# Reloaded expert rows of a mixture-of-experts layer: added on VectorE, or in PSUM by products with diagonal matrices of gates

### What is the reference?

```python
def moe(x, w_router, router_bias, w_gate, w_up, w_down):
    ...
    gates = (jax.nn.one_hot(e_idx, N_EXPERTS) * w[..., None]).sum(1)
    y = jnp.zeros_like(xt)
    for e in range(N_EXPERTS):
        hid = jax.nn.silu(xt @ w_gate[e]) * (xt @ w_up[e])
        y = y + gates[:, e:e + 1] * (hid @ w_down[e])
    return y.reshape(b, s, d)
...
f = moe(x, ...)
x = layer_norm(ALPHA * x + f, ln_ffn_g[layer], ln_ffn_b[layer])
```

### What does the change do?

`gate_diagonals` writes eight 128x128 diagonal matrices of gates on VectorE, after expert 1. `reloaded(t)` multiplies them with the reloaded rows on TensorE, as the first products of the sum in a tile's two banks; `from_memory` is gone. The waits on the slots and on `y_add` move with it.

```diff
+        gate_diag = at(67, 8 * P).rearrange("p (k t n) -> p k t n", k=2, t=NT)
...
-            a, b = (ring[:, (MOE[l] + p) % SLOTS, :] for p in (48, 49))
+            a, b = (ring[:, (MOE[l] + p) % SLOTS, :] for p in (46, 47))
...
 # late_rows, TensorE
                             ins = mm(ps[bank][:, :], late_tokens[n][:, t * P:(t + 1) * P], y[:, 512 * half:512 * (half + 1)],
-                                     n + p == 0, n + p == 2)
+                                     False, n + p == 2)
...
+                def reloaded(t):
+                    for k in range(2):
+                        if t == 1:
+                            filled(pe, MOE[l] + 48 + k)
+                        for half, bank in enumerate(LATE_BANKS[t]):
+                            mm(ps[bank][:, :], gate_diag[:, k, t, :], slot(MOE[l] + 48 + k, NT)[:, t, 512 * half:512 * (half + 1)],
+                               k == 0, False)
+
+                m.wait(pe, "y_add", 8)
                 m.wait(pe, "y_lo", 2)
                 m.wait(pe, "idx", 4)
-                part(0, 1)
-                part(0, 2)
+                for t in (1, 2):
+                    reloaded(t)
+                    part(0, t)
                 m.wait(pe, "y_lo", 4)
                 for t in range(NT):
                     if t in (0, NT - 1):
+                        reloaded(t)
                         part(0, t)
                     part(1, t)
...
 # moe_norm, ScalarE, layer 0
-                    m.wait(act, "y_add", 8)
+                    m.wait(act, "y_mm", NT)
                     conv_weight_high(1)
...
 # VectorE
-            def from_memory(l, k, t):
-
-                m, n = L[l], NT * k + t
-                m.wait(dve, "x_scaled", t + 1)
-                filled(dve, MOE[l] + 48 + k)
-                if n:
-                    m.wait(dve, "y_add", n)
-                stt(x_tok[:, t, :], slot(MOE[l] + 48 + k, NT)[:, t, :], g01[:, 4 * k + t:4 * k + t + 1], x_tok[:, t, :],
-                    ALU.mult, ALU.add).then_inc(m["y_add"], 1)
+            def gate_diagonals(l):
+
+                for k in range(2):
+                    for t in range(NT):
+                        ts(gate_diag[:, k, t, :], ident[:, :], g01[:, 4 * k + t:4 * k + t + 1], None, ALU.mult)\
+                            .then_inc(L[l]["y_add"], 1)
...
                 late_gates(l)
+                gate_diagonals(l)
                 late_slots(l, 0)
...
                 late_low(l, 0)
-                for t in range(NT):
-                    from_memory(l, 0, t)
                 late_low(l, 1)
-                for t in range(NT):
-                    from_memory(l, 1, t)
+                m.wait(dve, "x_scaled", NT)
...
 # GpSimd, ahead of layer 0's loads of convolution parameters
-                m.wait(pool, "idx_mm", 4)
+                m.wait(pool, "y_mm", NT)
```

More of the change, by code:

```diff
@@ L637, in experts @@
                             sp.dma_start(dst, expert_w(e, which)).then_inc(m["o_w"], 16)
+                    m.wait(sp, "o_yadd", 8)
             experts(0)
@@ L2098, in moe @@
                 with pool.If(n > 0):
-                    m.wait(pool, "y_add", 8)
+                    m.wait(pool, "w_mm", 96)
+                    for k in range(2):
+                        filled(pool, MOE[l] + 48 + k)
                     pool.dma_start(Y[l].rearrange("(p r) (a n) -> p (r a) n", p=P, n=P),
```

### What did one profiled run look like?

One profiled execution on the slowest core, in us unless ns is written; L12 is line 12 of the kernel. 1 busy time (PEld: TensorE's weight loads), 2 busy tenths in 40 slices (PEclk: granted clock), 3 DMA queues, 4 the chain that ended last, 5 costly groups with the idle time before them and its releaser, 6 DMA issues.

```text
span 1271.1 us, 15197 instructions
## 1 busy us (share of the span) xinstructions
PE 1173.1 (92%) x5617; PEld 894.9 (70%) x5617; DVE 900.2 (71%) x1074; ACT 675.5 (53%) x858; POOL 186.1 (15%) x135
## 2 busy tenths in 40 slices
PE   6999999999889999999948799989979999999981
PEld 5789866645778888888838566444667888888860
DVE  5222154734699998999866898554499999899977
ACT  4321045610458878878726345240257788887841
POOL 3000000010201122211100900000110212221104
PEclk9999999999899999999988899999999999999996
DMA  9875930032459999999780246450537999999831
GB/s 274 241 226 181 348 133 1 1 117 75 156 198 367 371 382 382 379 391 382 283 292 1 52 122 197 118 216 33 199 108 289 371 368 380 384 384 390 334 147 67
DMA packets 82089, 296.80 MB, mean 233 GB/s; under 512 B 10281, under 2 KB 29401, under 8 KB 73667
## 3 DMA queue, kind: packets, MB, share of 16 engines
q1 hardware_dynamic: 64464, 256.00, 54.1%
q0 software_dynamic: 13248, 30.30, 7.0%
q10 hardware_dynamic: 4324, 9.81, 2.8%
HBM read 273.60 MB, written 34.31 MB: 242 GB/s over the span
## 4 chain that ended last, share of the span: by engine, by line
PE 81%; DVE 12%; DMA 2%; ACT 2%; issue 1%; ACTq 0%; SPq 0%; DVEq 0%
PE ps L660 76%; DVE ring_part L1735 2%; PE ps L883 2%; PE ps L768 2%; DVE arena L1981 1%; DMA ring<-in_w_pw_dram 1%; DVE arena L1635 1%; PE ps L904 1%; DVE ring_part L1887 1%; DVE x_tok L1709 1%; DMA arena<-in_x_dram 1%; DVE xgT_lo L1728 1%; PE ps L674 1%; DVE x_tok L1913 0%; ACTq L568 0%
## 5 line engine op out<-in xcount | busy, mean ns | idle before, releaser
L1735 DVE TENSOR_TENSOR ring_part<-ring,x_hi 128x2048 fp32r<-128x2048 f32 x96 | 219.5, 2290 | 22.6 <-ACT x_hi L1127 21.2
L1735 DVE TENSOR_TENSOR ring_part<-ring,odd_hi 128x2048 fp32r<-128x2048 f32 x92 | 210.1, 2290 | 22.8 <-ACT odd_hi L1127 21.8
L1127 ACT ACTIVATE x_hi<-ring 128x2048 fp32r<-128x2048 f32 x96 | 183.9, 1920 | 56.8 <-PE ps L660 56.8
L1127 ACT ACTIVATE odd_hi<-ring 128x2048 fp32r<-128x2048 f32 x92 | 176.4, 1920 | 48.5 <-PE ps L660 48.3
L660 PE MATMUL ps<-ring_part,xgT_hi 128*128 128x512 f32 x512 | 200.6, 392 | 0.0
L660 PE MATMUL ps<-x_hi,ring_part 128*128 128x512 f32 x512 | 142.3, 400 | 13.8 <-DVE ring_part L1887 10.7
L660 PEld LDWEIGHTS ps<-x_hi,ring_part 128*128 128x128 f32 x512 | 97.8, 192 | 38.2 <-issue 17.7
L660 PEld LDWEIGHTS ps<-ring_part,xgT_hi 128*128 128x128 f32 x512 | 97.1, 190 | 19.4
L660 PE MATMUL ps<-x_hi,xgT_hi 128*128 128x512 f32 x256 | 102.8, 402 | 6.8 <-DVE xgT_lo L1728 6.8
L660 PE MATMUL ps<-x_hi,xgT_lo 128*128 128x512 f32 x256 | 101.1, 395 | 0.0
L660 PE MATMUL ps<-ring_part,hidT_hi 128*128 128x512 f32 x256 | 99.9, 390 | 0.0
(11 more groups left out here) (241 smaller groups left out, 2133.5 us busy)
## 6 DMA issues: line engine op xcount, KB each, us to landing
ring<-in_w_gate_dram SPq DMA_DIRECT2D x32, 2048.0 KB, 12.5
ring<-in_w_up_dram SPq DMA_DIRECT2D x32, 2048.0 KB, 12.5
ring<-in_w_down_dram SPq DMA_DIRECT2D x32, 2048.0 KB, 13.2
ring<-in_w_pw_dram SPq DMA_DIRECT2D x6, 2048.0 KB, 17.8
ring<-in_w_in_attn_dram SPq DMA_DIRECT2D x5, 2048.0 KB, 18.0
Y<-zeros SPq DMA_DIRECT2D x2, 4096.0 KB, 29.9
ring<-Y SPq DMA_DIRECT2D x4, 2048.0 KB, 12.6
bias_rep<-bias_one ACTq DMA_DIRECT2D x1, 4608.0 KB, 18.3
```

Of the source, the lines that this page charges most:

```text
L1127: return act.activation(out_, in_, ACT.Copy)
L1735: tt(slot_part(base + p, 1)[:, 0, n], slot(base + p, 1)[:, 0, n], hi_half(p, h).bitcast(F32), ALU.subtract).then_inc(m["e_lo"], 1)
```

### How long did it take before?

| | |
|---|---|
| median of 3 runs | 1278.55 us (1275.23 to 1280.7) |
| profiled execution, its own time | 1272.95 us |
| profiled execution, span | 1271.1 us |
| mean granted TensorE clock | 0.969 of full |
| TensorE busy | 1173.1 us (92%) |
| VectorE busy | 900.2 us (71%) |
| ScalarE busy | 675.5 us (53%) |
| GpSimd busy | 186.1 us (15%) |
| chain that ended last: TensorE, VectorE, DMA, ScalarE | 81%, 12%, 2%, 2% |
| one addition of reloaded rows, VectorE, 128x1024 (L1709), last layer | 1281 ns, mean of 8 |
| one write of `late_tokens`, VectorE, 128x128 (L1694) | 280 ns, median of 16 |

### Did it help?

The edit cost 0.93% of the run time.

The changed kernel took 1289.45 us (median of 8 runs, 1285.58 to 1295.09), the kernel before 1279.41 us (median of 8, 1275.23 to 1281.6). The ratio is 1.0093, 95% interval 1.0071 to 1.0115: slower by 11.9 us (0.0093 x 1279.41), 9.1 to 14.7 us; the two medians differ by 10.0 us. One of the 23 executions of the kernel before that stand beside the first four experiments took 2367.91 us and is left out of their medians and ratios.

The account below looks back on a forecast made before the run. The prediction took VectorE to bound the last layer's end before the change, and the float32 products on TensorE to cost more: 3.5 (last layer) + 3 (layer 0) + 1 (diagonals, loads) = 7.5 us, 1286 us, range 1280 to 1293.

Parts of the forecast that it names:

- The stretch that bounds: Last layer's end, before the norm: VectorE bounds it, with 5.52 us on the second four additions of reloaded rows.
- The last layer's tile 0: Last layer's end: tile 0, third in the new order, ready at about 1246 against 1242.4, about 3.5 us lost.
- The norm then runs at its old pace: Last layer, after tile 0: the norm keeps its pace, so the layer loses only about 3.5 us.
- Layer 0: Layer 0's end: ScalarE, which waited until 663.24 for convolution weights, now waits for TensorE until about 666, some 3 us lost.
- The diagonals and GpSimd's loads, 1 us together: Eight VectorE diagonals, 0.28 us each, in the experts' stretch with little slack, and GpSimd's later parameter loads: together 1 us.
- The way to the other side: Diagonal products at 0.23 us, tile 0 at about 1238.3, layer 0 weight-bound: 1274 us; chance of over 0.5% faster 0.06.

Follow-up runs that it names:

- first four experiments: Changed kernel with added products in one pass, 1273.93 us; without them, 1274.46 us; change in last layer only, 1285.09 us; diagonals written late, 1287.1 us.

### Why was the prediction right in its direction and low in its size?

The prediction was 1286 us, 7.5 us slower; measured were 1289.45 us, 11.9 us slower by the ratio of the runs (interval 9.1 to 14.7 us) and 10.0 us by the medians. The main cause of the outcome is what was forecast: 16 float32 products of 512 columns per layer stand behind the experts' last product on TensorE, each holding it 0.87 us, where a float32r product holds it 0.23 us. With the added products run in one pass (on another operand, so that this kernel leaves the reloaded rows out of the sum), and order, waits and loads unchanged, the kernel took 1273.93 us, 15.5 us less than the changed kernel and 0.3% less than the kernel before. The Trainium skill's page "FP8 and Floating Point Precision", section "TensorE Precision Notes", gives four passes for true float32; the rows here give nearly that, 0.87 / 0.23 = 3.8.

Point by point:

- The stretch that bounds: it was said that VectorE's eight additions of reloaded rows bound the last layer's end, and that TensorE would once they were gone. Right: in the trace after, VectorE's first addition of PSUM waits 11.91 us and TensorE ends the wait.
- The last layer's tile 0: forecast 3.5 us later, counted from the experts' last product. Measured 3.8 us (14.23 us against 10.43 us). Right.
- "The norm then runs at its old pace": wrong by 1.0 us. GpSimd's multiplications of the output tiles now begin only when all four tiles are in PSUM, and a VectorE operation of 0.16 us then waits 1.73 us for GpSimd's operation under way, where it waited 0.76 us. The moved wait was read in the diff for layer 0 only; it holds in the last layer too. In the one-pass kernel, with the same wait, TensorE was done early, ScalarE released that first multiplication as in the kernel before, and the VectorE operation took 0.75 us. The last layer's end lost 4.75 us in all.
- Layer 0: forecast 3 us, by a wait for TensorE that outlasts the load of the convolution's weights. From the first product behind expert 15 to ScalarE's copy of the weights it went from 18.1 to 21.3 us, and the whole stretch up to VectorE's convolution work grew by 2.3 us in the changed kernel's trace and by 3.1 us with the change in layer 0 alone. Right in size, but the picture of it missed that the load itself no longer took 18 us: with GpSimd's parameter loads out of the way the last load of weights lands 12.5 us after its issue in the one-pass kernel and in the changed one, and not 17.7 us as in the kernel before. In the changed kernel TensorE outlasts the load, so nothing of this shows. The line that delays GpSimd's loads, alone in the kernel before, took it from 1278.44 to 1272.7 us (ratio 0.9953, 0.9931 to 0.9976). The forecast had entered the later loads as a small cost.
- The diagonals and GpSimd's loads, 1 us together: this is the term most mis-sized. VectorE had no slack just there: its 1.68 us of diagonals made TensorE wait 1.7 us in place of 0.4 for the low parts of the next expert's rows, in each layer; at the end of layer 0's loop the delay was 1.25 us, so some 2.5 us in all. With the diagonals written at the end of the experts, where VectorE was idle 4.3 us, that wait was 0.4 us again and the kernel took 1287.1 us; its ratio to the kernel before (1.0069) and that of the changed kernel (1.0093) have intervals that overlap, so here it is the trace that shows the cost.
- The way to the other side: if the diagonal products ran at the late products' 0.23 us, 1274 us. They do not, but when they were made to, the kernel took 1273.93 us. The agreement is partly luck: that estimate left the layer 0 gain of the loads out, and the cost of the diagonals too.

Added up from the traces: 4.75 (last layer's end) + 2.3 to 3.1 (layer 0's end) + 2.5 (diagonals) = 9.6 to 10.4 us, inside the measured 9.1 to 14.7 us. With the change in the last layer only the kernel was 8.1 us slower, in layer 0 only 2.6 us. The 1.5 to 2.3 us by which the measured figure exceeds the sum were not located; they are less than its interval, and by the medians, 10.0 us, nothing is missing. The profiled executions differ by more, and part of that is TensorE's clock, which is told of below.

### What carries over to other kernels?

Additions moved to TensorE cost what its format costs: in float32 they made this kernel 0.9% slower, in one pass 0.3% faster. That is no more than the later loads alone gained (0.5%), so no run shows that the moved additions by themselves shorten the whole kernel, although with one-pass products the last layer's end, counted from the first product behind the experts, went from 39.2 to 35.4 us. Count the products behind the last product of the stage, at the pace of their own type in this trace, against the engine time that they free. Small instructions put into a loop at its limit can cost most of their time (here 1.25 of 1.68 us), so place them where the timeline shows the engine idle. When a change delays small loads, look at what large load they travelled beside: it may be the best line of the diff.

### What did the runs show of the hardware?

The granted clock of TensorE fell for stretches of some 3 us and more, at places that differ between the profiled executions, also where the code is the same. In the profiled execution of the changed kernel this happened in the last products of expert 15, layer 0. Windows of that stretch (busy time of each engine, then the granted clock, DMA share, GB/s):

```profile
640.00:642.40 2.40, 1.60 (x6) 1.30 (x7) 2.40 (x2) 0.75 (x2) 0.00 (x0) 0.94 1.05 394
642.40:645.40 3.00, 3.00 (x9) 2.34 (x8) 2.21 (x7) 0.00 (x0) 0.00 (x0) 0.50 1.06 389
645.40:648.00 2.60, 2.60 (x13) 2.16 (x12) 0.00 (x0) 0.00 (x0) 0.00 (x0) 0.97 1.04 380
```

At 0.50, the lower level of 1.2 GHz, products followed each other at 0.43 us, and at the full 2.4 GHz at 0.23 us; the stretch cost 1.6 us. TensorE had been idle for 1.84 us just before, in this execution as in that of the kernel before, where no such stretch followed. Likewise the stretch from one table load to the next in layer 1's routing took 21.2 us in the execution of the kernel before (915.96 to 937.18), 23.8 us in that of the changed one (922.67 to 946.48), and 23.8 us too in that of the kernel with GpSimd's line alone (920.22 to 944.02), whose code in that stage is the kernel before's. In the execution of the kernel before the granted clock there was 1.00 throughout; it was 0.50 from 940.67 to 943.67 in the changed one's and from 938.22 to 941.22 in the third. Such differences belong to the execution; two traces compared by their spans alone would have put them down to the change.

Among the runs of one kernel the longer ones are by and large those with a lower mean granted clock. With GpSimd's line alone the kernel took 1280.61 us at 0.961 and 1271.33 us at 0.969; the kernel before, beside it, took 1284.28 us at 0.960 and 1274.46 us at 0.967. The mean of the runs was 0.967 with that line, 0.963 without it, and 0.969 with the change in layer 0 only. So a part of the 6 us that the line gained may be clock, and a part of what the change in layer 0 cost may have come back through it. Whether these edits raise the clock or only met with a higher one, no run here shows.
